# Input rows and a weight slot moved by 16 and 32 bytes, one block read backwards, one with two passes exchanged

**Profile.** The page is one execution under the profiler, slowest core; times in us unless marked ns, Lnnn a source line. Parts: engine busy times, 40 slices in busy tenths (PEclk is TensorE's granted clock), DMA queues, the critical chain, the costliest instruction groups (busy, mean ns, idle before and its releaser), DMA issues.

```text
span 1998.1 us, 26696 instructions
## 1 busy us (share of the span) xinstructions
PE 1990.9 (100%) x9505; PEld 1668.7 (84%) x9505; DVE 877.9 (44%) x1467; ACT 732.3 (37%) x1034; POOL 1007.5 (50%) x795
## 2 busy tenths in 40 slices
PE   9999999999999999999999999999999999999999
PEld 8998887788888888888888888889888888888887
DVE  6587756535333322153334115677645523332124
ACT  6413234444222323232232225667643422322232
POOL 5444442245555544455555446565654555555443
PEclk9999999999999999999999999999999999999999
DMA  5233231133333332333332232332222333332332
GB/s 179 87 92 99 85 104 43 49 100 93 96 105 86 103 100 80 109 90 105 85 104 90 98 107 85 109 103 75 72 87 85 104 105 84 105 95 89 98 107 85
DMA packets 253787, 188.81 MB, mean 94 GB/s; under 512 B 6608, under 2 KB 249680, under 8 KB 253680
## 3 DMA queue, kind: packets, MB, share of 16 engines
q1 hardware_dynamic: 253024, 187.53, 31.5%
q10 hardware_dynamic: 688, 0.31, 0.1%
HBM read 180.93 MB, written 2.10 MB: 92 GB/s over the span
## 4 chain that ended last, share of the span: by engine, by line
PE 98%; ACT 1%; DVE 1%; issue 0%; DMA 0%; SPq 0%; ACTq 0%; DVEq 0%
PE ps L693 30%; PE ps L695 30%; PE ps L694 30%; PE ps L989 1%; PE ps L1141 1%; PE ps L1061 1%; PE ps L1062 1%; PE ps L1063 1%; PE ps L1129 1%; PE ps L1128 0%; PE ps L983 0%; PE ps L1111 0%; PE ps L1099 0%; PE ps L882 0%; PE ps L1098 0%
## 5 line engine op out<-in xcount | busy, mean ns | idle before, releaser
L566 POOL TENSOR_TENSOR wlo<-raw,whi 128x512 fp32r<-128x512 f32 (+2 forms) x636 | 852.9, 1373 | 862.1 <-ACT whi L1206 773.1
L693 PE MATMUL ps<-xh,whi 128*128 128x512 f32 (+1 forms) x1872 | 716.1, 383 | 0.0
L695 PE MATMUL ps<-xh,wlo 128*128 128x512 f32 (+1 forms) x1872 | 709.0, 379 | 0.0
L694 PE MATMUL ps<-xl,whi 128*128 128x512 f32 (+1 forms) x1872 | 708.7, 379 | 0.0
L1206 ACT ACTIVATE whi<-raw 128x2048 fp32r<-128x2048 f32 (+1 forms) x149 | 280.1, 1880 | 765.0 <-PE ps L695 764.9
L695 PEld LDWEIGHTS ps<-xh,wlo 128*128 128x128 f32 x1872 | 351.5, 188 | 66.8
L693 PEld LDWEIGHTS ps<-xh,whi 128*128 128x128 f32 x1872 | 351.7, 188 | 64.4 <-issue 0.7
L694 PEld LDWEIGHTS ps<-xl,whi 128*128 128x128 f32 x1872 | 352.0, 188 | 62.1 <-issue 0.7
L1736 DVE TENSOR_TENSOR tmp<-ps,rs 128x512 f32<-128x512 f32 x148 | 101.9, 691 | 313.1 <-PE ps L695 295.6
L695 PE MATMUL ps<-fh,wlo 128*128 128x512 f32 x528 | 205.4, 389 | 0.0
L693 PE MATMUL ps<-fh,whi 128*128 128x512 f32 x528 | 205.4, 389 | 0.0
(11 more groups left out here) (335 smaller groups left out, 2247.1 us busy)
## 6 DMA issues: line engine op xcount, KB each, us to landing
raw<-in_w_in SPq DMA_DIRECT2D x87, 512.0 KB, 4.6
raw<-in_w_gate_up SPq DMA_DIRECT2D x44, 512.0 KB, 4.7
raw<-in_ffn_w_gate SPq DMA_DIRECT2D x44, 512.0 KB, 4.0
raw<-in_ffn_w_up SPq DMA_DIRECT2D x44, 512.0 KB, 5.2
raw<-in_ffn_w_down SPq DMA_DIRECT2D x32, 512.0 KB, 4.0
raw<-in_w_down SPq DMA_DIRECT2D x16, 512.0 KB, 4.0
raw<-in_ffn_w_down SPq DMA_DIRECT2D x16, 384.0 KB, 3.6
raw<-in_w_b SPq DMA_DIRECT2D x8, 512.0 KB, 4.0
```

Of the source, the lines that this page charges most:

```text
L566: ins = pool.tensor_tensor(wlo[:, c % 2, cs], raw[:, c % 2, cs], whi[:, c % 2, cs].bitcast(F32), ALU.subtract)
L693: pe.matmul(o, w_of(whi), xhi, start=first, stop=False)
L694: pe.matmul(o, w_of(whi), xlo, start=False, stop=False)
L695: return pe.matmul(o, w_of(wlo), xhi, start=False, stop=last)
```

**Starting point.**

- time, 2 runs: 2000.34 and 2000.75 us, median 2000.55
- span of the profiled execution (first to last instruction): 1998.1 us
- granted TensorE clock, mean: 1.000
- TensorE matmul (PE): 1990.9 us busy, 9505 instructions
- TensorE weight load (PEld): 1668.7 us busy, 9505 instructions
- VectorE (DVE) / ScalarE (ACT) / GpSimd (POOL): 877.9 / 732.3 / 1007.5 us busy
- DMA: 188.81 MB, mean 94 GB/s

**Reference program.**

```python
def hybrid_layer(h, ...):
    ...
    hn = rms_norm(h, norm2_g)
    gate, up = jnp.split(hn @ w_gate_up, 2, axis=-1)
    return h + (jax.nn.silu(gate) * up) @ w_down

def second_block(x, p, ...):
    ...
        x = x + 0.5 * swiglu(rms_norm_2(x, ffn1_norm[i]), ffn1_w_gate[i], ffn1_w_up[i], ffn1_w_down[i])
    ...
        x = x + 0.5 * swiglu(rms_norm_2(x, ffn2_norm[i]), ffn2_w_gate[i], ffn2_w_up[i], ffn2_w_down[i])
    ...
```

**Patch.** A row of `xh` and `xl` becomes 584 elements (2336 bytes) instead of 576 (2304). `xl` begins 4 elements (16 bytes) later within its allocation. The second slot of `raw`, `whi` and `wlo` begins 2056 elements after the first instead of 2048. In feed-forward block 0 the matmuls of gate and up read the 512 columns of their input last to first and write their PSUM columns last to first as well, so that the result lies as before. In block 2 the low weight's pass of gate and up goes second instead of third. What lies behind these tiles in SBUF moves along with them.

```diff
-ROW = 576
+ROW = 584
+XL_LEAD = 4
+SLOT = 2048 + 8
...
-        xl = sb("xl", [P, DK, ROW], F32R)
+        xl = sb("xl", [P, XL_LEAD + DK * ROW], F32R)[:, XL_LEAD:XL_LEAD + DK * ROW].rearrange("p (k n) -> p k n", k=DK)
...
-        wide = [sb("raw", [P, EXT + 2 * CH]), sb("whi", [P, EXT + 2 * CH], F32R), sb("wlo", [P, EXT + 2 * CH], F32R)]
-        raw, whi, wlo = (w[:, EXT:EXT + 2 * CH].rearrange("p (s n) -> p s n", s=2) for w in wide)
+        wide = [sb("raw", [P, EXT + 2 * SLOT]), sb("whi", [P, EXT + 2 * SLOT], F32R), sb("wlo", [P, EXT + 2 * SLOT], F32R)]
+        raw, whi, wlo = (w[:, EXT:EXT + 2 * SLOT].rearrange("p (s n) -> p s n", s=2) for w in wide)
...
+            def passes_high_first(o, s, w_of, xhi, xlo, first, last):
+
+                pe.matmul(o, w_of(whi), xhi, start=first, stop=False)
+                pe.matmul(o, w_of(wlo), xhi, start=False, stop=False)
+                return pe.matmul(o, w_of(whi), xlo, start=False, stop=last)
...
-                            mm = passes(ps[0:m, b, :], s, w_of, hi[:, k, cs], lo[:, k, cs], k == 0, k == DK - 1)
+                            way = -1 if mirrored else 1
+                            mm = ordered(ps[0:m, b, ::way], s, w_of, hi[:, k, cs][:, ::way], lo[:, k, cs][:, ::way], k == 0, k == DK - 1)
...
             def ffn(f, S, X):
                 c = C_F[f]
-
-                chunk(c, xh, xl, X=X, between=(lambda: norm_sums(S, c)) if S == 2 else None,
+                how = dict(mirrored=f == 0, ordered=passes_high_first if f == 2 else passes)
+
+                chunk(c, xh, xl, X=X, **how, between=(lambda: norm_sums(S, c)) if S == 2 else None,
                       steps=None if S == 2 else lambda t, k: norm_sums(S, c) if (t, k) == SUMS_AT else None)
-                chunk(c + 1, xh, xl)
+                chunk(c + 1, xh, xl, **how)
                 with pe.Fori(0, FK // 2 - 1) as i:
                     for j in range(2):
-                        chunk(c + 2 + j, xh, xl, 2, i)
+                        chunk(c + 2 + j, xh, xl, 2, i, **how)
```

More of the change, by code:

```diff
@@ L755, in opening, with chunk @@
                 index_row(DK - 1)
-            def chunk(c, hi, lo, per=0, i=None, X=None, full=(False, False), widths=(P, P), between=None, steps=None, ready=None):
+            def chunk(c, hi, lo, per=0, i=None, X=None, full=(False, False), widths=(P, P), between=None, steps=None, ready=None, mirrored=False, ordered=passes):
                 s, w = c % 2, sum(widths)
```

**Estimate beforehand.** The prediction took TensorE, at full granted clock, to bound the kernel. Staggering, exchanged passes and the backward block were each put at 0 us, summing to 0 us and 2000.5 us, range 1992 to 2012.

**After the run.** The kernel now needs 1.9% more time.

The changed kernel takes 2039.33 us (2 runs, 2039.25 to 2039.41) against 2000.55 us before: 38.8 us more, a ratio of 1.0194 (95% interval 1.0164 to 1.0223). The profiled execution spans 2037.6 us against 1998.1, that is 39.5 us more.

A forecast was written before the change was run, and what follows sets the result against it.

The forecast's parts named there:

- TensorE sets the end: Whole kernel: TensorE is 98% of the chain that ended last, so only the pace between matmuls counts; later landings are absorbed.
- The staggering of the inputs: Matmuls on the shifted input rows: a 32-byte shift shows no price in the 264-column matmuls, so 0 us.
- The weight load of 0.19 us: Full-width matmuls: each one's own weight load fits under the 226.7 ns pace and does not limit.
- Exchanging two passes: Gate and up of block 2: only the order of three weight loads changes, all made anyway; 0 us.
- The block read backwards: Gate and up of block 0: 1056 matmuls of the same columns at an unchanged pace; 0 us.
- the rival: Block 0: reversed columns go at half pace, adding 227 us, about 2228 us; slower by over 2% had chance 0.15.
- the other rival: 5040 full-width input matmuls: shifts remove the fixed 11 ns, saving 55 us (1945 us); faster by over 2% had chance 0.04.

**Why the prediction was wrong.**

The main cause of the 38.8 us: before the change all weight tiles and all 512-column inputs start at the same place modulo 256 bytes. The change takes the weight tiles away from it, and then the full-width matmuls go at about 232 to 234 ns a step (from the start of one to the start of the next) in place of 226.7. With the weights alone put at their new addresses, inputs and orders left as they were, the kernel took 2039.48 us, as much as with the whole change. With everything in SBUF moved together by 32 bytes it took 1999.99 us. Staggering the inputs alone breaks the common start too: 2022.33 us.

- TensorE sets the end, and only the pace from one matmul to the next counts: this held. The chain is 98% TensorE before and after, the conversion of weights waits for TensorE in both, and 39.6 us of longer steps make up the 39.5 us of the span.
- The staggering of the inputs was put at 0 us, because a 32-byte shift showed no price: this is the step that failed, together with the place of the weights, which had no term at all (the next two points). It rested on the 264-column matmuls, whose halves start 32 bytes apart and take 0.36 and 0.37 us a triplet. By the allocations, those halves start at 64 and 96 modulo 256, and the weights at 128. Neither half was the undisplaced case, so their likeness could not show what leaving it costs. The narrow matmuls also don't react here: all 624 of them together took 77.1 us before and 76.9 after. With only the inputs staggered, the full-width ones did: the kernel took 22.3 us longer.
- The weight load of 0.19 us was said to fit under the matmul and not to limit: its length does fit, 188 ns before and after. The step missed that the load reads SBUF while the columns are being read, and that the place of one against the other changes the pace. For shifted addresses the prediction weighed only landings and conversions. Moving the second slot alone by 32 bytes cost 24.0 us (2023.89 against 1999.91), nearly all of it in the chunks of that slot.
- It also gave no term to the longer input tiles pushing `raw`, `whi` and `wlo` on, so that the first slot moves too. That is why the ways down and the other projections, which read nothing staggered, pay 8.8 and 5.1 us.
- Exchanging two passes was put at 0 us: this held; in block 2, with all addresses as before, a high-weight matmul keeps a length of 389 ns.
- The block read backwards was put at 0 us, with 227 us at half pace as the rival: neither. Reversed rows with every address as before cost 233 ns a step, and the kernel with both orders alone took 2007.68 us, 7.65 us more than before. The rival's direction was right, its size about thirty times too large.
- The shifts might have removed 11 fixed ns from each matmul, by the other rival: no kernel had a median below 1999.9 us, and chunks whose weights and columns all start alike stay at 226.7 ns a step.

The parts don't add up: the weights' new place alone costs 39.5 us, the staggered inputs alone 22.3 and the orders alone 7.65, together 69 against the 38.8 of the whole change. Once the common start is broken, single steps of gate and up take 224 to 242 ns in these kernels, and a second move only puts them elsewhere in that span: gate and up of block 0 takes 239.8 us before, 245.7 us with the weights moved alone and 248.0 us with everything, the reversed rows included.

The Trainium skill, TensorE: Matmul & The Clock Gate, section "Step-by-step: what each phase is for", says that TensorE has two independent SBUF read ports and that "Loading the next tile's weights doesn't steal SBUF read bandwidth from the running matmul." By that rule the weights' place would not matter; these runs differ from it, by some 6 ns a step for float32r tiles, and the measurement decides. Why a common start is the faster place stays open: the runs show that it is, and not what happens in the memory.

**What to carry to other kernels.**

Where TensorE loads weights for every matmul and is the bound, let the weight tiles and the columns start at the same place modulo 256 bytes, in every slot and every row; here that is worth 2% of the kernel's time. After any change in the size of a tile, work out anew where the tiles behind it have come to lie. Before a row is taken as proof that a shift is free, check that one of its two cases is the undisturbed one.

**What the runs showed of the hardware.**

- The pace of a 512-column float32r matmul with its own 128 x 128 weight load depends on where weights and columns start against one another modulo 256 bytes: 226.7 ns where all start alike, on average 233 ns with the weights of one slot 32 bytes off and 232 ns with them 128 bytes off.
- The distance of a single step's two starts doesn't fix its length. With all weights of a slot 32 bytes off, the steps alternate between about 232 and 235 ns. With staggered rows and unmoved weights single steps lie between 225 and 238 ns; those on the row that still starts where the weights start take 230 ns, and some at other distances are faster than 226.7. What else decides stays open.
- The weights that are being loaded count, and not only those in use: the step that loads the first weights of a slot moved by 32 bytes, with unmoved weights and columns in use, took 235 ns in place of 226.7.
- The place that both share doesn't matter: moved by 32 bytes together, the kernel took 1999.99 us.
- Rows that are read and written back to front, with every tile at its place of before, take 233 ns a step, 3% more and not a multiple. Whether the reversed read or the reversed write in PSUM causes it was not separated.
- The 264-column matmuls on the inputs showed no such price: all 624 together took 77.1 us before and 76.9 with the whole change. Why they don't react stays open.
